# Three q/k/v units opened together in the adaLN start, and adaLN steps 1024 columns wide, in a two-layer decoder trunk

### Which function is being tuned?

```python
for i in range(DEPTH):                       # 2
    mod = silu(c) @ ada_w[i] + ada_b[i]      # c: (1, 2048), ada_w[i]: (2048, 12288)
    sh_mix, sc_mix, g_mix, sh_mlp, sc_mlp, g_mlp = jnp.split(mod, 6, axis=-1)
    h = rmsnorm(x, norm_mix[i]) * (1 + sc_mix) + sh_mix
    if i == 0:
        q, k, v, f_logit = split(h @ fox_w_in)           # 3 x 2048 and 16 columns
        F = cumsum(log_sigmoid(f_logit + b_f))
        p = softmax(causal(q @ k.T / sqrt(128) + F_t - F_s))
        mix = (p @ v) @ fox_w_out
    else:
        b_gate, c_gate, u = split(h @ conv_w_in)
        mix = (b_gate * conv3(c_gate * u)) @ conv_w_out
    x = x + g_mix * mix
    h = rmsnorm(x, norm_mlp[i]) * (1 + sc_mlp) + sh_mlp
    x = x + g_mlp * (square(relu(h @ mlp_w_up[i])) @ mlp_w_down[i])
return rmsnorm(x, final_norm)
```

### Which lines change?

- Units 0, 1 and 2 (q, k, v of group 0) are open at once in three pairs of PSUM banks. Each quarter of h is used by two pairs of k, two of q and two of v; pair n of the start is `start_order(n)`.
- The start's adaLN tiles hold scale and shift together (2 chunks x 2 x 512 columns), are loaded from GpSimd's queue instead of SyncE's, and VectorE's steps on them are 1024 elements wide. VectorE still has 12 of each 16 chunks, TensorE 4.
- The other adaLN steps are 1024 columns wide too, from four tiles of 0.5 MB instead of two of 1 MB; the tables of steps per chunk are redrawn, and units 0 to 2 carry none. The shift and scale of the MLP and the first gate are done in another order.
- The negative cumulated forget rows stay in SBUF (`nf`: high parts in rows 0 to 15, low parts in 32 to 47) and are added to the scores by a matmul with a broadcast column of a selector; before, they went to DRAM and came back by head group. The forget logits are accumulated quarter by quarter.
- The scores of group 0 and the transposes of its probabilities are done in unit 3, its values in unit 4.

```diff
-A_START = 2 * NG
-ADA = ([(b, n) for n in range(NG) for b in (SC_MIX0, SH_MIX0)]
-       + [(b, n) for b in (3, 4, 2, 5, 6, 7, 8, 9, 10, 11) for n in range(NG)])
-A_MLP0 = A_START + 3 * NG
-A_CONV = A_MLP0 + 4 * NG
-A_MLP1 = A_CONV + 2 * NG
-A_END = A_MLP1 + NG
+NA = 2 * NU
+NH = D // NA
+ADA = ([(3, 0), (3, 1), (4, 0), (2, 0), (4, 1), (2, 1)]
+       + [(b, n) for b in (5, 6, 7, 8, 9, 10, 11) for n in range(NH)])
+A_GATE0 = 3
+A_MLP0 = 3 * NH
...
+A_MLP1 = A_CONV + 2 * NH
+A_END = A_MLP1 + NH
+TILES = 4
...
-DENSE = [2] * 8
...
-HALF = [2, 1, 2, 1, 2, 1, 2, 1]
...
+ORDER = (1, 0, 2)
+DENSE = [1] * 8
+SEVEN = [1] * 7 + [0]
+NINE = [2] + [1] * 7
+TEN = [2, 1, 1, 1] * 2
+SIX = [1, 1, 1, 0, 1, 1, 1, 0]
+HALF = [1, 0] * 4
...
-PLAN_QKV = plan([NONE] + [DENSE, LIGHT] + [DENSE, DENSE, LIGHT] * 3 + [MOST, MOST, MOST, [2, 2, 2, 0, 0, 0, 0, 0]])
-PLAN_SLICE = plan([NONE, HALF, HALF, HALF, HALF, LIGHT, LIGHT, NONE])
-PLAN_CONV = plan([NONE, DENSE, [1] * 7 + [0]] + [HALF, DENSE, [1] * 7 + [0]] * 3)
+PLAN_QKV = plan([NONE] * 3 + [DENSE, NINE, DENSE, NINE, TEN, DENSE, NINE, [2, 1, 2, 1, 1, 2, 1, 1], DENSE]
+                + [[0] * 6 + [1, 1], TEN, [1] * 4 + [0] * 4, NONE])
+PLAN_SLICE = plan([NONE, SIX, SIX, SIX, SEVEN, SEVEN, NONE, NONE])
+PLAN_CONV = plan([NONE, DENSE, SIX] + [HALF, DENSE, SIX] * 2 + [HALF, DENSE, [1, 1] + [0] * 6])
...
-            return Unit(u, u % 2, u // 2)
+            return Unit(u, u % 2, u // 2, 4 if u == 2 else None)
...
+        def start_order(n):
+            return ORDER[n % 6 // 2], 2 * (n // 6) + n % 2
...
-                        sp.wait_ge(split_ready, NE * (u - 1) + 2 * q + 2)
+            def unit(u, w, row0, col):
+                for q in range(NQ):
+                    sp.wait_ge(split_ready, NE * (u - 1) + 2 * q + 2)
                     sp.dma_start(raw[:, q], quarter(w, row0, q, col)).then_inc(raw_arrived[q], 16)
-            for i in range(A_START):
-                for q in range(NQ):
-                    t = NQ * i + q
-                    if t >= RING:
-                        sp.wait_ge(start_steps, START_DVE * (t - RING + 1))
...
-                    sp.dma_start(start_ring[:, t % RING], ada_quarter(i, q)).then_inc(start_arrived[t % RING], 16)
-                if i % 2 == 0:
-                    unit(0, fox_w_in[0], 0, 0, [i // 2], first=True)
+            for i in range(3 * NQ):
+                m, u = i // 3, ORDER[i % 3]
+                if i >= NQ:
+                    sp.wait_ge(split_ready, 2 * (i - NQ) + 2)
+                sp.wait_ge(start_steps, START_STEPS[min(START_TILES, 8 * m + 6 + 2 * (i % 3))])
+                sp.dma_start(raw[:, i % NQ], quarter(fox_w_in[0], 0, m, D * u)).then_inc(raw_arrived[i % NQ], 16)
...
+            def start_load(t):
+                m, r = t // 8, t % 8
+                if t >= RING:
+                    pool.wait_ge(start_steps, START_STEPS[t - RING + 1])
+                    pool.wait_ge(start_used, (t - RING + 1) // 2)
+                for b in range(2):
+                    pool.dma_start(start_ring[:, t % RING, :, b, :],
+                                   ada_w[0].rearrange("(k p) n -> p k n", p=P)[:, 2 * r:2 * r + 2, ds(D * b + NU * m, NU)]
+                                   ).then_inc(start_arrived[t % RING], 16)
...
+            for t in range(KC * A_END):
+                if t < TILES:
+                    pool.wait_ge(start_steps, START_STEPS[START_TILES - 1 + t // 2])
+                    if t >= 2:
+                        pool.wait_ge(start_used, START_TILES // 2)
                 else:
-                    pool.wait_ge(ada_steps, QK * (t - 1))
-                pool.dma_start(ada_raw[:, t % 2], ada_quarter(A_START + t // NQ, t % NQ)).then_inc(ada_arrived[t % 2], 16)
-                if t == 1:
...
+                    pool.wait_ge(ada_steps, t - TILES + 1)
+                pool.dma_start(ada_raw[:, t % TILES, :], ada_tile(t // KC, t % KC)).then_inc(ada_arrived[t % TILES], 16)
...
+            def start_tile(m, r):
+                t = 8 * m + r
+                if r == 1 and m:
+                    pe.wait_ge(start_mod, m)
+                pe.wait_ge(start_arrived[t % RING], 32 * (t // RING + 1))
+                k = 2 * r + 1
+                for b in range(2):
                     for j in range(NB):
-                        last = mm(ps[:, 6 + i % 2, j:j + 1], start_ring[:, t % RING, k % QK, P * j:P * (j + 1)],
...
+                        col = NB * b + j
+                        last = mm(ps[:, 6, col:col + 1], start_ring[:, t % RING, 1, b, P * j:P * (j + 1)],
+                                  ca[:, k:k + 1], start=(r == 1 and b == 0 and j == 0), stop=False, skip_group_check=True)
                 last.then_inc(start_used, 1)
...
+            def start_sum(m):
+                pe.wait_ge(start_steps, START_STEPS[8 * (m + 1)])
+                for b in range(2):
+                    for j in range(NB):
+                        col = NB * b + j
+                        last = mm(ps[:, 6, col:col + 1], start_accs[m % 2][:, b, P * j:P * (j + 1)], ones[:, 0:1],
+                                  start=False, stop=True, skip_group_check=True)
                 last.then_inc(start_summed, 1)
...
+            def start_pair(n):
+                u, e = start_order(n)
+                if n == 0:
+                    pe.wait_ge(x_copied, NG)
+                pe.wait_ge(split_ready, n + 1)
+                pe.wait_ge(h_ready, e + 1)
+                (tok_pair if u == 2 else chan_pair)(at(u), e, h, n % WR).then_inc(split_used, 1)
...
+            def forget_logits(m):
+                if m == 0:
+                    pe.wait_ge(wf_split, 2)
+                pe.wait_ge(h_ready, 2 * m + 2)
+                o = ps[0:H, 7, :]
+                for k in range(NB * m, NB * (m + 1)):
+                    mm(o, wf_hi[:, k, :], h[:, k, :, :].rearrange("p s t -> p (s t)"), start=(k == 0), stop=False,
+                       skip_group_check=True)
+                    last = mm(o[:, 0:T], wf_lo[:, k, :], h[:, k, 0, :], start=False, stop=(k == KC - 1), skip_group_check=True)
+                if m == NG - 1:
+                    last.then_inc(f_done, 1)
...
+            start_tile(0, 1)
+            turn_vectors()
+            start_tile(0, 3)
+            turn_x(0)
+            start_tile(0, 5)
+            turn_x(1)
+            turn_x(2)
+            start_tile(0, 7)
+            turn_x(3)
+            start_sum(0)
+            for m in range(1, NG):
+                n = 6 * (m - 1)
+                if m > 1:
+                    start_pair(n - 2)
+                    start_pair(n - 1)
+                start_tile(m, 1)
+                start_pair(n)
+                start_pair(n + 1)
+                start_tile(m, 3)
+                start_pair(n + 2)
+                forget_logits(m - 1)
+                start_tile(m, 5)
+                start_pair(n + 3)
+                start_tile(m, 7)
+                start_sum(m)
+            n = 6 * (NG - 1)
+            start_pair(n - 2)
+            start_pair(n - 1)
+            forget_logits(NG - 1)
+            for i in range(6):
+                start_pair(n + i)
+                if i == 2:
+                    forget_turn()
+                if i == 4:
+                    forget_sums()
...
+                q = qs if g else mid[:, NB:2 * NB, :, :]
                 for j in range(NB):
+                    pick = sel[:, NB * g + j:NB * g + j + 1].broadcast_to([4 * H, P])
...
+                        qh, ql = q[:, j, 0, P * b:P * (b + 1)], q[:, j, 1, P * b:P * (b + 1)]
...
-                        mm(o, ones_r[:, :], nf_row[:, j, 0:n], start=False, stop=False)
+                        mm(o, pick, nf[:, 0:n], start=False, stop=False)
...
+            for u in range(3, 3 * NG):
                 g, t = u // 3, u % 3
-                if t == 0:
+                if u == 3:
+                    extra = {2: lambda: scores(0), 7: lambda: turn_probs(0)}
+                elif u == 4:
+                    extra = {2: lambda: mix_values(0)}
+                elif t == 0:
                     extra = {2: lambda: mix_values(g - 1)}
                 elif t == 1:
-                    extra = None if g else {0: forget_logits, 4: forget_turn, 6: forget_sums}
+                    extra = None
                 else:
-                    extra = {1 if g else 2: lambda: scores(g), 7: lambda: turn_probs(g)}
-                pairs(at(u), h, tok_pair if t == 2 else chan_pair, after=sums(QKV_SUM, A_START, u, qkv_gate, extra))
+                    extra = {1: lambda: scores(g), 7: lambda: turn_probs(g)}
...
+            def start_split(n):
+                i = n // 2
+                if n % 2 == 0:
+                    act.wait_ge(raw_arrived[i % NQ], 16 * (i // NQ + 1))
+                if n >= WR:
+                    act.wait_ge(split_used, n - WR + 1)
+                op(w_hi[:, n % WR], raw[:, i % NQ, EK * (n % 2):EK * (n % 2 + 1)], ACT.Copy).then_inc(hi_ready, 1)
...
```

(227 more changed lines are left out.)

254 lines of the change are left out of this document (121 added, 133 removed).

### Where does the old version spend its time?

One profiled execution on the slowest core, in us unless ns is written; L12 is line 12 of the kernel. 1 busy time (PEld: TensorE's weight loads), 2 busy tenths in 40 slices (PEclk: granted clock), 3 DMA queues, 4 the chain that ended last, 5 costly groups with the idle time before them and its releaser, 6 DMA issues.

```text
span 2418.6 us, 29208 instructions
## 1 busy us (share of the span) xinstructions
PE 2322.3 (96%) x11331; PEld 1961.3 (81%) x11331; DVE 1694.2 (70%) x1930; ACT 1051.6 (43%) x1183; POOL 124.4 (5%) x176
## 2 busy tenths in 40 slices
PE   6789999998999999999998999998999999999998
PEld 6779999876888888888886888886888888888886
DVE  5866888886886876876876788765787555455455
ACT  4143444435434434434445444444543443443443
POOL 0000000010000000000100000000000000000000
PEclk9689999999999999999999999999999999999999
DMA  9965788894986986986984888874787655655563
GB/s 364 363 235 201 280 304 311 276 334 153 319 298 219 317 298 217 317 299 217 319 298 163 299 312 309 306 244 156 252 305 243 191 186 186 200 184 188 191 206 122
DMA packets 267537, 615.66 MB, mean 255 GB/s; under 512 B 11672, under 2 KB 12040, under 8 KB 266512
## 3 DMA queue, kind: packets, MB, share of 16 engines
q1 hardware_dynamic: 219968, 437.29, 53.7%
q0 software_dynamic: 43520, 167.78, 19.2%
q10 hardware_dynamic: 3920, 8.75, 1.0%
HBM read 611.66 MB, written 2.13 MB: 254 GB/s over the span
## 4 chain that ended last, share of the span: by engine, by line
PE 85%; DVE 6%; DMA 4%; ACT 3%; issue 2%; SPq 0%; ACTq 0%; DVEq 0%
PE ps L405 24%; PE ps L407 24%; PE ps L406 24%; DMA ada_raw<-in_ada_w_dram 3%; PE ps L393 3%; PE ps L394 3%; PE ps L395 3%; DVE acc L1104 2%; DVE w_lo L1092 2%; PE ps L634 1%; DMA start_ring<-in_ada_w_dram 1%; PE ps L472 1%; ACT w_hi L704 1%; PE ps L441 1%; ACT scratch L850 1%
## 5 line engine op out<-in xcount | busy, mean ns | idle before, releaser
L1092 DVE TENSOR_TENSOR w_lo<-raw,w_hi 128x1024 fp32r<-128x1024 f32 x768 | 938.8, 1223 | 564.6 <-ACT w_hi L704 562.2
L704 ACT ACTIVATE w_hi<-raw 128x1024 fp32r<-128x1024 f32 x760 | 804.5, 1060 | 1162.6 <-PE ps L407 1056.8
L405 PE MATMUL ps<-w_hi,h 128*128 128x512 f32 x1536 | 610.0, 397 | 7.9 <-DVE h L1201 6.5
L407 PE MATMUL ps<-w_lo,h 128*128 128x512 f32 x1536 | 601.2, 391 | 0.0
L406 PE MATMUL ps<-w_hi,h 128*128 128x512 f32 x1536 | 600.7, 391 | 0.0
L405 PE MATMUL ps<-w_hi,mid 128*128 128x512 f32 x1280 | 505.3, 395 | 1.8 <-DVE mid L1548 1.8
L407 PE MATMUL ps<-w_lo,mid 128*128 128x512 f32 x1280 | 499.0, 390 | 0.0
L406 PE MATMUL ps<-w_hi,mid 128*128 128x512 f32 x1280 | 498.9, 390 | 0.0
L1104 DVE SCALAR_TENSOR_TENSOR acc<-ada_raw,ca,acc 128x512 f32<-128x512 f32 x600 | 448.6, 748 | 30.3 <-DMA ada_raw<-in_ada_w_dram 22.6
L405 PEld LDWEIGHTS ps<-w_hi,h 128*128 128x128 f32 x1536 | 290.3, 189 | 72.4 <-issue 10.7
L407 PEld LDWEIGHTS ps<-w_lo,h 128*128 128x128 f32 x1536 | 290.0, 189 | 61.8
(11 more groups left out here) (168 smaller groups left out, 1141.8 us busy)
## 6 DMA issues: line engine op xcount, KB each, us to landing
ada_raw<-in_ada_w_dram POOLq DMA_DIRECT2D x160, 1024.0 KB, 7.1
raw<-in_mlp_w_up_dram SPq DMA_DIRECT2D x128, 1024.0 KB, 5.3
raw<-in_mlp_w_down_dram SPq DMA_DIRECT2D x128, 1024.0 KB, 5.2
raw<-in_fox_w_in_dram SPq DMA_DIRECT2D x48, 1024.0 KB, 5.5
raw<-in_conv_w_in_dram SPq DMA_DIRECT2D x48, 1024.0 KB, 7.3
start_ring<-in_ada_w_dram SPq DMA_DIRECT2D x32, 1024.0 KB, 9.6
raw<-in_fox_w_out_dram SPq DMA_DIRECT2D x16, 1024.0 KB, 6.1
raw<-in_conv_w_out_dram SPq DMA_DIRECT2D x16, 1024.0 KB, 5.3
```

Source lines behind the costliest of these rows:

```text
L405: mm(o, xh, hi, start=(k == 0), stop=False)
L407: last = mm(o, xh, lo, start=False, stop=(k == KC - 1))
L704: op(w_hi[:, e % WR], raw[:, e // 2, EK * (e % 2):EK * (e % 2 + 1)], ACT.Copy).then_inc(hi_ready, 1)
L1092: v.tensor_tensor(w_lo[:, e % WR], raw[:, e // 2, EK * (e % 2):EK * (e % 2 + 1)], w_hi[:, e % WR].bitcast(F32), ALU.subtract).then_inc(spl ...
```

### How fast was the old version?

| | before |
|---|---|
| time, median of 3 | 2416.14 us (2415.15 to 2422.11) |
| profiled execution: time, span | 2420.63 us, 2418.6 us |
| busy: TensorE, VectorE, ScalarE, GpSimd | 2322.3, 1694.2, 1051.6, 124.4 us |
| mean granted TensorE clock | 0.977 |
| DMA moved | 615.66 MB, mean 255 GB/s |
| TensorE waits from 110 to 620 us, longest | 6.1 us (L612, after a normalisation step), 5.2 us (L555, "issue", first scores), 4.9 us (L438, adaLN gate sum), 4.8 us in 4 (L566, transposes of the probabilities), 4.7 us (L479, adaLN sum) |
| adaLN steps after the start (L1104 and the first of each block) | 748 ns each at 128x512 |
| chunk subtraction (L1092) | 1223 ns each at 128x1024 |

### What was predicted before the run?

DMA was taken to bound the kernel until about 110 us, TensorE from 200 us on. Starting unit 3 earlier gains 36 us (210 - 174), 450 to 540 us may give 3, DMA loses 3: 2380 us, range 2364 to 2400.

### What happened to the run time?

Change in run time: -0.45%.

| | before | after |
|---|---|---|
| time, median of 18 | 2420.36 us | 2409.07 us |
| ratio, 95% interval | | 0.9955 [0.9947, 0.9963] |
| span of the profiled execution | 2418.6 us | 2405.5 us |
| busy: TensorE, VectorE, GpSimd | 2322.3, 1694.2, 124.4 us | 2321.5, 1631.0, 220.3 us |

A forecast was written before the change was run, and what follows sets the result against it.

The forecast's parts named there:

- the adaLN start is bound by DMA: Until about 110 us: DMA at 372 GB/s limits; 6.3 MB more cost 17 us, last adaLN tile near 125 us.
- the tile used at 108 us was the last one: Start of the kernel before: its last adaLN tile is used at 108 us, the base for 125 us.
- the next matmul on h came 19 us later: Behind the last adaLN tile: 19 us to the next matmul on h, now partly filled by held pairs.
- TensorE on the last quarter of h at 144 us: End of the start: 125 us plus 19 us, with two held chunk pairs filling part of the gap.
- six more pairs take 20 us: Ahead of unit 3: six pairs of 24 matmuls, 17 us at full clock, 30 at the low one, 20 taken.
- unit 3 starts near 164 us: After the six pairs: unit 3 begins near 164 us, against 209.9 us in the kernel before.
- the scores and transposes of group 0 cost about 10 us wherever they stand: First scores and transposes, about 10 us, move behind unit 3's start, leaving 210 - 174 = 36 us gained.
- the lead at unit 3 reaches the end: From 200 us on TensorE is 98% busy, so unit 3's gain in start time, 36 us, should reach the end.
- wider adaLN steps give almost nothing: Wider adaLN steps save VectorE time where TensorE is the limit, so almost nothing is gained.
- q, k and v units lose 3 us to DMA: Units 3 to 11 want 4.2 + 4.7 MB each in 25 us, 355 GB/s, near the limit: 3 us lost.
- the rival that DMA sustains only 323 GB/s: Start 18 us longer, units 3 to 11 25 us more, some in-order queue waits: ends at 2425 us; slower 0.03.
- the output projection may give 3 us: From 450 to 540 us, where TensorE is busy 85 of 90 us, 3 us may be gained.

### Why was the prediction wrong in size?

The forecast was faster, by 36 us, to 2380 us in a range of 2364 to 2400. The direction held; the size did not: 2409.07 us, 11 us faster. The main cause of what was missed is two costs of TensorE that the sum put at nothing: a 20.8 us wait for the scaled x near the start, and a slow matmul of 64 rows in the attention scores. With both undone the changed kernel takes 2375.69 us, 43.9 us less than before. The main cause of the 11 us that were gained, as the traces have it, is the 16 chunk pairs of three units that TensorE now does under the adaLN loads instead of six of one: from 110 to 200 us it is busy 90.0 of 90 us (75.8 before), and it starts unit 3 at 176 us instead of 210. No run had this part of the change alone.

- **That the adaLN start is bound by DMA, so that 6.3 MB more cost 17 us and the last adaLN tile is used near 125 us instead of 108.** This step failed. In the changed kernel that tile was used at 143.3 us, with 330 GB/s over the first 110 us. The start was not bound by DMA but by TensorE, which stood still for 20.8 us until 46.3 us and was then busy for 59.7 of the 60 us from 50 to 110. The scaling of x stands behind the rounding of a weight chunk on ScalarE, and that chunk's load now goes out late (30.3 us) and lands at 42.9 us. No adaLN load was issued from 29.2 to 52.0 us, because places for the tiles come free only as TensorE uses them. With the roundings moved behind x and nothing else, the first transpose began at 30.1 us, DMA ran at 386 GB/s from 50 to 110 us, the last adaLN tile was used at 131.4 us, and the kernel took 2394.75 us, 13.5 us less than the changed kernel (each against its own runs of before). The two kernels show this before any run: the roundings stand ahead of the scaling in both, and only the first load's issue has moved.
- **That the tile used at 108 us was the last one, and that the next matmul on h came 19 us later.** This reading of the kernel before was wrong. The tile at 108 us is the last of the seventh block of 512 columns; those of the eighth are used behind it, the last one near 116 us (four tiles of eight matmuls):

```profile
112.59 5.17 PE L472 MATMUL ps<-ca,start_ring 128*128 128x1 f32 x32
```

  So 17 us more give 133 us and not 125, near the 131.4 us measured with the roundings moved behind x. From the last tile to the next matmul on h it took 11 us and not 19 (13.7 us with both costs undone). In the sum the two errors cancel: it had TensorE on the last quarter of h at 144 us, and with both costs undone it was there at 144.6 us. That the two cancel is luck of the split, and no sign that its terms were right.
- **That six more pairs take 20 us and unit 3 starts near 164 us.** Unit 3 started at 176.3 us; with both costs undone at 164.1 us, 19.5 us behind the start of the last quarter. This term was right.
- **That the scores and transposes of group 0 cost about 10 us wherever they stand.** This step failed too, and for all four groups. The forget rows are now added by a matmul of 64 rows between matmuls of 128 rows, a change of form that the sum gave no price. Each costs 0.34 us more at full clock, shared by itself and the matmul behind it; with 32 of them that is 10.9 us. The granted clock also fell to its lower level (1.2 GHz) during two of the four scores: they took 7.4, 9.3, 7.4 and 10.0 us, 34.1 in all, for 22.9 before. With 128 rows, the rest of them zero, they took 4.7 us each, the clock stayed at the higher level (2.4 GHz) from 151 to 450 us, and the kernel took 2390.96 us, 17.3 us less than the changed kernel (each against its own runs of before). The other way round, 64 rows in the kernel before made it 20 us slower (2440.29 us). The Trainium skill, page "TensorEngine Tiling (Array Packing)", section "Key Properties", says that changing the tiling mode drains TensorE, and its section "When to Use Tiling" ties a contract dimension of 64 to 2× row tiling. The traces agree with a drain at each change: the time is lost at the 64-row matmul and again at the next one of 128 rows. That the hardware changes its mode there is not shown; the runs show only that the row count makes the difference.
- **That the lead at unit 3 reaches the end.** The lead is how much earlier than the kernel before TensorE reaches the same place. This step held once nothing was lost on TensorE behind it: with both costs undone the lead was 39.5 us at the scores of group 1, 39.4 us at those of group 3, and 43.7 us at the end. In the changed kernel it shrank from 24.7 to 16.3 us between the same two scores, which is where the slow scores and the lower clock lie.
- **That wider adaLN steps give almost nothing, and that q, k and v units lose 3 us to DMA.** VectorE's busy time fell by 63 us, and what came of it beside the rest was not run alone. With both costs undone DMA moved 321 GB/s from 200 to 450 us, and TensorE waited for no adaLN tile there, so neither the 3 us set against the change nor the rival that DMA sustains only 323 GB/s took the time.
- **That the output projection may give 3 us.** In line with it: with both costs undone the lead grew by 4.3 us between the scores of group 3 and the end. Which part of the rest that was is not shown.

With both costs undone the gain is 8 us more than the 36 forecast, so the sum was not exact beside them either. The scores of group 0 account for about 4 us: they had been priced as they ran before, 8.8 us at the lower clock, and take 4.7 us at the higher one. The 3 us for DMA were not lost, and the end gave about 1 us more than forecast.

### What carries over to other kernels?

When a change moves the issue of a load, find every in-order engine that waits for it and read what stands behind that wait in its program: here 1.2 us of work on x, held behind a weight chunk that nobody needed yet, made TensorE wait 20.8 us instead of 5.0 and cost the kernel 13.5. When TensorE is the limit, price each matmul of a new shape in the place where it stands, not by its count of columns: a 64-row matmul among 128-row ones took more than twice the time of one with 128 rows (0.25 to 0.31 us for 0.12), and padded with zero rows it took 0.12 us again. A forecast of what is gained by starting earlier should name what would newly be first to wait, for a stage bound by DMA on average can still be set by one wait of the engine that frees its ring.

### What did the runs show of the hardware?

- A matmul of 64 rows between matmuls of 128 rows, float32r, took 0.25 to 0.31 us and the one behind it 0.26 us, for 0.11 to 0.12 and 0.06 to 0.11 us when all had 128 rows: 0.34 us more for each change there and back, at the full granted clock (measured over two blocks of five matmuls, 1.82 us for 1.14). A stationary operand that is one column read with stride 0 cost nothing (0.12 us with 128 rows).
- The lower clock came with it: in the three kernels with 64 rows (the changed one, the same with x first on ScalarE, and the kernel before with 64 rows) the granted clock fell to 1.2 GHz two or three times between 200 and 450 us, for 3.4 to 10.2 us, each time during the scores. In the three with 128 rows it did not fall there once (mean 0.97 against 1.00).
